# One layer, 1 core: sums of the attention result made raw during the B units, halved transfers and one bank read per weight tile in the last stage

### Which function is being tuned?

```
h    = rmsnorm(x) * norm_w
proj = h @ w_in                                  # 2048 -> 6400
A (8 heads): two softmax maps each, a = p0 - lam * p1, oa = a @ va, causal, dense
             ya = rmsnorm(oa) * subln_w * (1 - lam_init) * silu(ga)
B (16 heads, 2 kv heads): window of 128, with sinks: yb = ob * silu(gb)
out  = x + concat(ya, yb) @ w_out                # 2048 x 2048
```

### Which lines change?

Six parts. (1) The sums S3 (unit 8) and S2, S1, S4 (units 9 to 11, the last two of eight tiles in the last stage) are made by DVE from y rows loaded raw from `scr_y` into `tbuf` (`w_out_sums`), and stored to a new DRAM tensor `scr_s` (`y_sums_dram`). S3 takes one instruction per tile, the other three take one each: 8 + 24. (2) Every left operand is loaded raw into its place in `hT_lo`, two tiles and 512 tokens at a time (0.5 MB, `load_left`), and split in place by ACT and DVE; POOL keeps only S3's 8 low parts. (3) The first product, the residual and the output move in halves of 0.5 MB, at tiles of their own. (4) `sum_group(g, r)` takes one bank at each of four tiles, and ACT's copies of groups 0 and 1 likewise. (5) In the first two steps of the last stage PE's turns, probabilities and values stand one or two tiles earlier, and ACT's last copy and DVE's last `y_out` stand ahead of the split of tile 8. (6) The last residual additions stand at the end. The output's arithmetic changes only in how the sums are rounded.

```diff
+STORED_SUM = {"S2": 0, "S1": 1, "S4": 2, "S3": 3}
+LOADED_LEFT = ["A11"] + LEFTS
+LEFT_LOADS = {27: ("S2", 3), 28: ("S1", 0), 31: ("S1", 1), 32: ("S1", 2), 34: ("S1", 3), 42: ("S4", 0), 44: ("S4", 1),
+              46: ("S4", 2), 48: ("S4", 3), 53: ("A22", 0), 55: ("A22", 1), 57: ("A22", 2), 59: ("A22", 3)}
+RES_LOADS = {0: (17, 20), 1: (23, 24), 2: (40, 41), 3: (50, 51), 4: (64, 65), 5: (72, 73), 6: (80, 81), 7: (88, 89)}
+SPLIT_AT = {"A12": 9, "S2": 27, "S1": 36, "S4": 50, "A22": 64}
...
+def sum_steps(first, s):
+    if first == AH:
+        return [("S3", s // 2, s % 2)]
+    if first < len(KINDS) and first > AH:
+        kk, m = 2 * (first - AH - 1) + (s > 9), s - (11 if s > 9 else 4)
+        return [("S", kk, m)] if m in (0, 2, 3, 4, 5) else []
+    return []
...
+            def load_left(x, pair):
+                lo, hi = 2 * pair, 2 * pair + 2
+                if x == "S3":
+                    sp.wait_ge(sm["s3_stored"], 16 * HALF_K)
+                elif x in STORED_SUM:
+                    sp.wait_ge(sm["s_stored"], 16 * hi)
+                else:
+                    y_stored(hi - 1 + (0 if x == "A11" else HALF_K))
+                if x in ("S1", "S4", "A22"):
+                    sp.wait_ge(sm["w_used"], NQ_OUT + HALF_K * {"S1": 0, "A22": 2, "S4": 4}[x])
+                else:
+                    sp.wait_ge(sm["w_used"], NQ_IN - 4 + (LEFT_AT[x][0] + hi - 1) // 4 + 1)
...
+                sp.dma_start(hT_lo[:, k + lo:k + hi, t:t + 512].bitcast(F32), src.rearrange("(k p) t -> p k t", p=P))\
+                  .then_inc(left_in[left_seq(x, lo)], 16)
...
+            def load_row(k):
+                if k < 2:
+                    sp.wait_ge(sm["t_stored"], 64 * 2 * AH)
+                else:
+                    sp.wait_ge(sm["s3_stored"], 16 * (k - 1))
+                y_stored(k)
+                c = k % 2 * 2
+                sp.dma_start(tbuf[:, c:c + 2, :].rearrange("p a t -> p (a t)"), scr_y[k * P:(k + 1) * P, :])\
+                  .then_inc(y_row_in[k % 2], 16)
+            def store_s3(k):
+                sp.wait_ge(sm["s3_sum"], k + 1)
+                sp.dma_start(scr_s[3, k * P:(k + 1) * P, :], tbuf[:, k % 2 * 2, :]).then_inc(sm["s3_stored"], 16)
+            def load_rows(kk, b):
+                sp.wait_ge(sm["s3_stored"], 16 * HALF_K)
+                wait(sp, sm["s_stored"], 16 * kk)
+                y_stored(HALF_K + kk)
+                r = 1024 * b + kk * P
+                sp.dma_start(tbuf[:, 2 * b:2 * b + 2, :].rearrange("p a t -> p (a t)"), scr_y[r:r + P, :])\
+                  .then_inc(sm["y_rows_in"], 16)
+            def store_s(kk):
+                sp.wait_ge(sm["s_sum"], 3 * kk + 3)
+                sp.dma_start(scr_s[0:3, kk * P:(kk + 1) * P, :].rearrange("m r t -> r m t"), tbuf[:, 0:3, :])\
+                  .then_inc(sm["s_stored"], 16)
...
-                    if t in (20, 22, 24):
-                        load_y(t // 2 - 6)
                     if first == len(KINDS) and s == 1:
                         store_y(step_at(-1, it, first), it, first)
-                        load_y(7)
...
+                    if 16 <= t < 20:
+                        load_left("S3", t - 16)
+                    if t in (22, 23, 25):
+                        load_left("A12", {22: 0, 23: 1, 25: 2}[t])
+                    if t in (24, 26):
+                        load_left("S2", t // 2 - 12)
+                    for what, k, m in sum_steps(first, s):
+                        if what == "S3" and m == 0:
+                            if k:
+                                store_s3(k - 1)
+                            load_row(k)
+                        elif what == "S" and m == 0:
+                            for b in range(2):
+                                load_rows(k, b)
+                        elif what == "S" and m == 5:
+                            store_s(k)
+                    if s == 0 and AH < first <= len(KINDS):
+                        if first == AH + 1:
+                            store_s3(HALF_K - 1)
+                        else:
+                            store_s(2 * (first - AH - 1) - 1)
+                    if first == len(KINDS) and s == 1:
+                        load_left("A12", 3)
                     if first == len(KINDS) and s == 2:
+                        load_left("S2", 2)
+                        for b in range(2):
+                            load_rows(6, b)
...
                 load_w_out(j + 4)
-                if j == 40:
-                    load_a22()
+                if j in (16, 25):
+                    store_s(6 if j == 16 else 7)
+                if j in (18, 19):
+                    load_rows(7, j - 18)
+                if j in (21, 22):
+                    load_p1(1, j - 21)
+                if j in LEFT_LOADS:
+                    load_left(*LEFT_LOADS[j])
+                for e, at in RES_LOADS.items():
+                    if j in at:
+                        load_res(e, at.index(j))
                 for e, g in enumerate(STORED[:-1]):
-                    if j == 8 * (g + 1) + 2:
-                        store_out(e)
-                    if j == 8 * (g + 1) + 5 and e + 2 < len(STORED):
-                        load_res(e + 2)
+                    f = 8 * (g + 1) + (5 if e < 2 else 4)
+                    if j in (f, f + 1):
+                        store_out(e, j - f)
...
+                        if s == 0:
+                            out_tile(0)
+                            turn_tile(tb[0], 0, use_number(tb[1], it, first), bank_of(tb[1], first))
+                            out_tile(1)
+                            out_tile(2)
+                            turn_probs(back1, it, first)
+                            out_tile(3)
+                        elif s == 1:
+                            out_tile(4)
+                            values(back1, it, first)
+                            turn_tile(tb[0], 1, use_number(tb[1], it, first), bank_of(tb[1], first))
+                            for j in range(5, 8):
+                                out_tile(j)
...
+            def sum_s3(k):
+                dve.wait_ge(y_row_in[k % 2], 16 * (k // 2 + 1))
+                c = k % 2 * 2
+                tt(tbuf[:, c, :], tbuf[:, c, :], tbuf[:, c + 1, :], ALU.subtract).then_inc(sm["s3_sum"], 1)
+            def sum_s(kk, m):
+                if m == 0:
+                    dve.wait_ge(sm["y_rows_in"], 32 * (kk + 1))
+                else:
+                    dve.wait_ge(sm["s_sum"], 3 * kk + m)
+                a11, a21, a12, a22 = (tbuf[:, j, :] for j in range(4))
+                dst, a, b = ((a21, a21, a22), (a11, a21, a11), (a12, a12, a11))[m]
+                tt(dst, a, b, ALU.subtract if m else ALU.add).then_inc(sm["s_sum"], 1)
...
+                for x, kk in split_at(j - 1):
+                    low_of(x, kk)
+                if 15 <= j < 18:
+                    sum_s(6, j - 15)
+                if 25 <= j < 28:
+                    sum_s(7, j - 25)
+                for e in range(2):
+                    if 0 <= j - (8 * (e + 3) + 2) < 4:
+                        add_before(e, j - (8 * (e + 3) + 2))
+                for g in range(2, len(GROUPS) - 1):
+                    r = j - (8 * (g + 1) + (4 if g < 4 else 3))
+                    if 0 <= r < 4:
+                        sum_group(g, r)
                 for n in range(2):
+                    if 0 <= j - (8 * (n + 5) + 7) < 4:
+                        add_to_z(n, j - (8 * (n + 5) + 7))
+                for e, g in enumerate(STORED[:-1]):
+                    if e >= 2 and 0 <= j - (8 * (g + 1) - 1) < 4:
+                        add_before(e, j - (8 * (g + 1) - 1))
...
                         for j in range(4 * s + 2, 4 * s + 6):
+                            if j == 8:
+                                y_out(back1, it, first)
                             split_w(NQ_OUT + j, j % 4)
                             out_work(j)
...
+                    for what, k, m in sum_steps(first, s):
+                        if what == "S3" and m:
+                            sum_s3(k)
+                        elif what == "S" and 2 <= m < 5:
+                            sum_s(k, m - 2)
...
-                    for name in S3_STEPS.get(y_time(first, s), "").split():
-                        s3_step(name)
+                    if 19 <= y_time(first, s) < 19 + HALF_K:
+                        s3_low(y_time(first, s) - 19)
```

282 lines of the change are left out of this document (93 added, 189 removed).

### What does the profiler show before the change?

One profiled execution on the slowest core, in us unless ns is written; L12 is line 12 of the kernel. 1 busy time (PEld: TensorE's weight loads), 2 busy tenths in 40 slices (PEclk: granted clock), 3 DMA queues, 4 the chain that ended last, 5 costly groups with the idle time before them and its releaser, 6 DMA issues.

```text
span 1798.9 us, 28362 instructions
## 1 busy us (share of the span) xinstructions
PE 1752.6 (97%) x8904; PEld 1474.8 (82%) x8904; DVE 1219.1 (68%) x2465; ACT 812.8 (45%) x2154; POOL 428.1 (24%) x652
## 2 busy tenths in 40 slices
PE   7999999999999999999999999999999989999998
PEld 7978888888888888888888888888888767777777
DVE  6732675776757667577675776867768777676654
ACT  5411445454445445444554454544444565432221
POOL 3221221412214123132231322313214254000000
PEclk9999999999999999999999999999999999999999
DMA  6223333433433334333344342333323653545354
GB/s 234 66 77 88 116 106 122 126 107 109 122 121 119 112 96 129 121 105 117 101 125 134 94 128 78 92 98 92 94 84 86 207 174 106 182 165 187 135 187 164
DMA packets 265611, 220.64 MB, mean 123 GB/s; under 512 B 30897, under 2 KB 219313, under 8 KB 264369
## 3 DMA queue, kind: packets, MB, share of 16 engines
q1 hardware_dynamic: 265520, 219.51, 38.8%
HBM read 157.58 MB, written 61.87 MB: 122 GB/s over the span
## 4 chain that ended last, share of the span: by engine, by line
PE 76%; DMA 7%; DVE 7%; ACT 2%; issue 1%; SPq 1%; DVEq 0%; ACTq 0%
PE ps_a L974 20%; PE ps_a L976 20%; PE ps_a L975 20%; DMA w_raw_sb<-w_out_sums_dram 4%; DMA w_raw_sb<-in_w_out 3%; PE ps_b L1065 3%; PE ps_a L1025 3%; PE ps_b L1080 3%; PE ps_a L1024 3%; DVE w_lo_sb L1261 2%; PE ps_b L1018 2%; PE ps_b L1111 1%; ACT w_hi_sb L726 1%; PE ps_b L1082 1%; DVE w_out_sums L1261 1%
## 5 line engine op out<-in xcount | busy, mean ns | idle before, releaser
L974 PE MATMUL ps_a<-hT_hi,w_hi_sb 128*128 128x512 f32 x1600 | 653.1, 408 | 5.4 <-DVE w_lo_sb L1261 3.2
L976 PE MATMUL ps_a<-hT_hi,w_lo_sb 128*128 128x512 f32 x1600 | 628.3, 393 | 0.0
L975 PE MATMUL ps_a<-hT_lo,w_hi_sb 128*128 128x512 f32 x1600 | 625.4, 391 | 0.0
L976 PEld LDWEIGHTS ps_a<-hT_hi,w_lo_sb 128*128 128x128 f32 x1600 | 301.0, 188 | 67.0
L974 PEld LDWEIGHTS ps_a<-hT_hi,w_hi_sb 128*128 128x128 f32 x1600 | 302.0, 189 | 65.4 <-DVE w_lo_sb L1261 3.7
L975 PEld LDWEIGHTS ps_a<-hT_lo,w_hi_sb 128*128 128x128 f32 x1600 | 302.7, 189 | 54.6
L1261 DVE TENSOR_TENSOR w_lo_sb<-w_raw_sb,w_hi_sb 128x512 fp32r<-128x512 f32 x305 | 224.0, 735 | 152.3 <-ACT w_hi_sb L726 150.7
L726 ACT ACTIVATE w_hi_sb<-w_raw_sb 128x512 fp32r<-128x512 f32 x304 | 189.9, 626 | 203.8 <-DMA w_raw_sb<-w_out_sums_dram 115.5
L1261 DVE TENSOR_TENSOR ps_a<-ps_a,mask 128x128 f32<-128x128 f32 (+2 forms) x192 | 78.0, 419 | 205.3 <-PE ps_a L1025 204.6
L838 ACT ACTIVATE attention_parts<-ps_b 128x512 fp32r<-128x512 f32 (+3 forms) x160 | 76.8, 521 | 208.3 <-PE ps_b L1065 208.3
L944 ACT ACTIVATE expd<-ps_a,neg_max 128x256 f32<-128x256 f32 (+7 forms) x128 | 95.0, 742 | 158.3 <-DVE neg_max L1544 155.7
(11 more groups left out here) (158 smaller groups left out, 2859.8 us busy)
## 6 DMA issues: line engine op xcount, KB each, us to landing
w_raw_sb<-in_w_in SPq DMA_DIRECT2D x192, 256.0 KB, 3.0
w_out_sums<-in_w_out SPq DMA_DIRECT2D x64, 256.0 KB, 3.8
w_out_sums_dram<-w_out_sums SPq DMA_DIRECT2D x64, 256.0 KB, 2.8
w_raw_sb<-w_out_sums_dram SPq DMA_DIRECT2D x64, 256.0 KB, 2.9
qkv_a_dram<-stage_rows SPq DMA_DIRECT2D x48, 256.0 KB, 2.6
qkv_sb<-qkv_a_dram SPq DMA_DIRECT2D x64, 192.0 KB, 2.9
w_raw_sb<-in_w_out SPq DMA_DIRECT2D x48, 256.0 KB, 3.3
x_raw_sb<-in_x SPq DMA_DIRECT2D x8, 1024.0 KB, 5.0
```

The lines of the kernel that those rows point to most:

```text
L974: pe.matmul(dst, a_hi, b_hi, start=start, stop=False)
L975: pe.matmul(dst, a_hi, b_lo, start=False, stop=False)
L976: return pe.matmul(dst, a_lo, b_hi, start=False, stop=stop)
```

### What were the times without the change?

| | |
|---|---|
| time, median of 3 runs | 1803.43 us (1801.83 to 1803.76) |
| the profiled execution | 1800.66 us, its span 1798.9 us |
| PE busy | 1752.6 us, 97% of the span |
| DVE busy | 1219.1 us, 68% |
| ACT busy | 812.8 us, 45% |
| POOL busy | 428.1 us, 24% |
| DMA | 220.64 MB, mean 123 GB/s |

### What happened to the run time?

Faster: a run takes 1.0% less time than it did.

| | median of the runs | from | to | profiled execution | its span |
|---|---|---|---|---|---|
| before | 1803.30 us | 1801.83 | 1803.76 | 1800.66 | 1798.9 |
| changed | 1784.91 us | 1782.93 | 1786.91 | 1786.45 | 1784.3 |

The ratio is 0.9899, with a 95% interval of 0.9880 to 0.9918: 18.4 us faster. The forecast was 1788 us. The forecast was for the median.

A forecast was written before the change was run, and what follows sets the result against it. PE's own work sets the floor, with at most 28.4 us of waits to win; 1800.66 - 2.3 - 4.7 + 1 - 6.6 - 3 = 1785.1 us, plus 2.8 for the median gives 1787.9 us, range 1780 to 1797.

The forecast's parts named there:

- The seam: Start of the last stage: earlier values and last y_out free tile 8's bank in time, -2.3 us.
- the sign of 4 us: Last stage: tile 12's weights would be issued 4 us or more ahead of that tile's turn.
- The bursts: Last stage, tiles 16 and 20: fewer bytes ahead of their weight loads remove PE's waits, -4.7 us.
- +1 for the new transfers: Last stage, between weight loads of tiles 20 and 38: 17 more transfers of 0.5 or 0.75 MB cost 1 us.
- The rival of the bursts as the new bound: Last stage: waits return at tiles 24 to 38, +6 us instead of +1, 1793 us; chance 0.2.
- The bank sums: Last stage: single bank sums per tile and fewer raw sums on DVE remove PE's remaining waits, -6.6 us.
- the change does nothing: Last stage: weight path is as slow as PE, so waits move to other tiles, 1803 us; chance 0.05.
- Units 8 to 10: DVE's 20 added sums there are covered by existing waits and PE is not idle, cost 0.
- Unit 11: Fewer POOL sums and earlier loads, less new DVE sums, shorten the unit from 94 to about 91 us, -3 us.
- the second rival: Unit 11 gives nothing, three DVE sums on its loop against a POOL never waited for long, 1791 us; chance 0.2.
- POOL and DVE: Unit 11: with two thirds of POOL's instructions gone, DVE is stretched less, -2.3 us.
- The loads: Unit 11: removing 1 MB loads ahead of gate loads gives back DVE's gate wait and PE's k wait, 2.9 us.

The follow-up runs named there:

- before_short_s4: Kernel before, with DVE's 24 raw sums for S4 on 8 columns instead of 512; 1797.20 us, ratio to before 0.9960.
- run_and_raw_sums: Changed kernel with each group's four bank sums in one run and 24 raw S4 sums put back on DVE; 1793.85 us, ratio to before 0.9959.
- before_short_pool: Kernel before, with 16 of POOL's 24 S3 instructions in unit 11 on 8 columns instead of 512; 1802.28 us, ratio to before 0.9996.
- three_moves: Changed kernel with earlier bank evacuation and later A12 and S2 loads in unit 11, probabilities turned one tile later; 1782.76 us, ratio to before 0.9898.
- short_sums_u11: Changed kernel with unit 11's six DVE sums for S1, S2, S4 on 8 columns instead of 512; 1781.64 us, ratio to before 0.9890.
- sums_on_pool: three_moves with unit 11's six sums on POOL instead of DVE; 1781.21 us, ratio to before 0.9878.
- loads_in_bursts: Changed kernel with first-product and residual loads bunched ahead of tiles 16 and 20, later residual and output halves back to back; 1791.10 us, ratio to before 0.9936.

### Why was the prediction right, and where not?

**The seam, -2.3 us.** The wait of 2.28 us is the right one, and 2.5 us come back when the seam is undone. That the sizes agree is luck in part: the term left out that PE now needs the bank of the probabilities one tile too early, 1.2 us, and also that the tiles behind are fed a little better, 1.8 us. The weights of tile 12 are issued 9.4 us ahead of that tile's turn, as the sign said, but before it was some 7 us, so the sign of 4 us told nothing.

**The bursts, -4.7 us, and +1 for the new transfers.** The mechanism is right and both sizes were off. Undone, 2.3 and 3.4 us of waits return at tiles 16 and 20 and 6.3 us in all. The price of more and smaller transfers is nothing that shows: no wait stands between tiles 20 and 38, though from 1514 to 1600 us the loads of weights took a median of 3.1 us (from `w_out_sums_dram`, 2.8 before) and 4.2 us (from `w_out`, 3.0 before). The rival of the bursts as the new bound did not happen. The Trainium skill's page "DMA: Bandwidth & Descriptors" (section "Bandwidth") advises transfers of 1 MiB or more for the sake of throughput. Nothing here contradicts that, but throughput was not what PE waited for, with the DMA engines at a share of 0.65 in the last stage: what counted is how much stands ahead of the one load that PE needs.

**The bank sums, -6.6 us.** The waits are gone, and the size is of the right order (before_short_s4 gives 7.2 with an interval of 4.0 to 10.5, run_and_raw_sums 10.4, with its sums at other tiles than before). The cause as I gave it does not hold. I ascribed the waits to the run behind a wait for PE, and let the raw sums be an addition. In the changed kernel the run alone costs 0.2 us and the raw sums alone nothing; only where the run meets a DVE that is 5 us behind does PE wait. For the tiles where raw sums stand, either half of the change would have done. The waits at tile 67 and three from the end, 3.0 of the 6.6 us, have no raw sum beside them, and what each of them needed was not taken apart. The rival "the change does nothing", a weight path as slow as PE, is out.

**Units 8 to 10, 0 us.** Right: 1220.00 of 1220 us busy.

**Unit 11, -3 us.** This step failed, by a sign that the prediction names ("if unit 11 is as long as it was"). The unit took 87.2 us in the mean of eight profiles against 87.6 in the mean of before and before_short_s4, whose unit 11 is that of before. What the second rival says of unit 11, that it gives nothing, was the case; its time, 1791 us, was not, since more was won elsewhere. By its terms:

- POOL and DVE, -2.3 us: the stretching is real and is worth nothing in the kernel's time (before_short_pool). It agrees in kind with the Trainium skill's page "SBUF — State Buffer" (section "SBUF: two separate sides"), by which VectorE instructions with two inputs in SBUF and GpSimd exclude each other: 2.38 us beside POOL, 1.29 us without. The block of DVE that comes back does bring PE forward, by 1.0 us, and the next wait takes that back: the load of k in before_short_pool. In the changed kernel it is ACT. There the two low parts take 1.28 us, the values start at 1441.54 instead of 1442.03, and then ACT's high part of S3, which I did not see, stands 0.52 us ahead of the evacuation that PE waits for: 1.42 us became 1.91, and PE goes on at 1444.50 instead of 1444.47.
- The loads, -2.9 us: the waits moved. DVE waits 2.0 us for gates, where it waited 1.9, and k came up to 2.1 us late at a new place, behind 768 KB and 512 KB of the change's own transfers. With the 512 KB elsewhere (three_moves) its last part lands in 2.7 instead of 5.3 us, the wait is gone, and the unit is hardly shorter.
- The new sums, +2.4 us: measured 2.6 (84.6 against 87.2), in one profile.

**The sum.** By the profile it was 1785.1 for 1786.45 us. Two errors stand against each other in it, and that they nearly cancel is luck: unit 11 took 0.8 us more instead of 3 less, and the last stage gave 15.3 us instead of 12.6. The 2.8 us that I added for the median did not carry over to the changed kernel, whose median lies 1.5 us below its profile. The profile of before is one of its short executions, that of the changed kernel one of its long ones. A likely part of it, not shown by a run of its own: the profile of before_short_pool, whose last stage is before's, took 1804.24 us, and that stage 3.7 us more than in before's profile, with longer waits and the lower clock behind two of them. The changed kernel has only the wait at the seam left there.

### What carries over to other kernels?

A wait that shows one instruction run in front of it may need a second cause; put each back alone and both together before one is named. Take away load from the engine whose loop is the bound (in unit 11 DVE, as far as short_sums_u11 and sums_on_pool show it with a profile each), not from the engine or queue that a wait names: the other waits only change places. A load that is needed soon should have little ahead of it in its queue; here the size of each transfer mattered less than that (waits of 2.04 and 2.70 us behind transfers of 1 MB, 2.30 and 3.36 us behind the same bytes in halves, none with the halves spread out).

### What did the hardware show that I had not expected?

Behind some waits TensorE runs at half clock (1.2 instead of 2.4 GHz) for a while, and this multiplies small changes of a landing. A wait of 1.00 us for k was followed by full clock, one of 2.14 us by matmuls of 0.63 us; one of 2.53 us at tile 59 by a clock of 0.57 over 4 us; one of 1.36 us at 20 us by none, one of 2.99 us by a clock of 0.76 over 4 us. The length of that one wait doesn't decide it: at tile 20 the clock stayed at 1.00 behind 3.36 us in loads_in_bursts and 2.70 us in before, and fell behind 2.22 us in before_short_s4 and 3.93 us in before_short_pool; in unit 11 of before it was 0.65 from 1444 to 1448 behind a wait of 1.42 us. What does decide it the runs leave open. Longer waits with the lower clock behind them make up 2.4 + 1.4 of the 4.3 us between the two profiles of one kernel.

POOL at work stretches DVE's two low parts from 1.29 to 2.38 us. PE waited for them, and the kernel's time still did not depend on it.
